# Turning the feed-forward's rows by DMA instead of on TensorE, in a two-layer hybrid encoder

### Which function is being tuned?

```python
h = rmsnorm(x, norm_mix_pre[l])
p = h @ w_in[l]
y_f = fourier_mix(fp)                       # 2-D DFT over sequence and group channels, real part
y_g = gla_bidirectional(h, qp, kp, vp, gp, af, ab, ...)   # chunks of 64, forward + backward scan
m = jnp.concatenate([y_f, y_g], axis=-1) @ w_out[l]
x = x + rmsnorm(m, norm_mix_post[l])
h2 = rmsnorm(x, norm_ffn_pre[l])
f = (jax.nn.silu(h2 @ w_ffn_gate[l]) * (h2 @ w_ffn_up[l])) @ w_ffn_down[l]    # width 2816
x = x + rmsnorm(f, norm_ffn_post[l])
```

### What does the change do?

In groups 1 to 7 of each layer TensorE's turns are gone. SyncE, after issuing the third weight pair of the group, waits for each normalised tile and for the last up matmul of the group before, and issues a transposing DMA straight into e_hTv. put_h then multiplies there in place. norm_x waits for the DMA to have read its buffer (two buffers), and the third down projection no longer waits for put_h. Group 0 is turned as before.

```diff
-            def turn_h(g, j):
-                tl = g * 4 + j
-                b = (4, 5, 0, 2)[j]
-                tp = bank[b].bitcast(BF16)
+            def turn_h(j):
+                tp = bank[(4, 5, 0, 2)[j]].bitcast(BF16)
                 if j >= 2:
-                    w.wait_ge(s_rt1, l, "d", tl)
-                elif g > 0:
-                    w.wait_ge(s_rt1, l, "f", tl - 4 - j)
-                w.wait_ge(s_hb, l, "e", tl)
+                    w.wait_ge(s_rt1, l, "d", j)
+                w.wait_ge(s_hb, l, "e", j)
...
-                if j == 2 and g + 1 < 8:
-                    w.wait_ge(s_hTe, l, g + 1, 1)
...
-                    turn_h(g + 1, 0)
-                    turn_h(g + 1, 1)
                 down(g, 1)
...
                 down(g, 2)
-                if nxt:
-                    turn_h(g + 1, 2)
-                    turn_h(g + 1, 3)
...
                 if tl >= 2:
-                    w.wait_ge(s_tr, l, "e", (tl - 2) // 4, (tl - 2) % 4)
+                    w.wait_ge(*((s_tr, l, tl - 2) if tl < 6 else (s_ht[(tl - 2) % 4], l, (tl - 2) // 4)))
...
             def put_h(g, j):
-                w.wait_ge(s_tr, l, "e", g, j)
-                if g > 0:
-                    w.wait_ge(s_up, l, (g - 1) * NF + NF - 1)
-                else:
+
+                place = e_hTv[:, :, tok(j)]
+                if g == 0:
+                    w.wait_ge(s_tr, l, j)
                     w.wait_ge(s_yts, l, 3)
                     w.wait_ge(s_ytg0, l)
-                e.tensor_tensor(out=e_hTv[:, :, j * 128:(j + 1) * 128], in0=bank[(4, 5, 0, 2)[j]].bitcast(BF16).rearrange("p (c t) -> p c t", c=8),
-                                in1=nwv[:, l, :].unsqueeze(2).to_broadcast([128, 8, 128]), op=ALU.mult).then_inc(*s_hTe(l, g, j))
+                    turned = bank[(4, 5, 0, 2)[j]].bitcast(BF16).rearrange("p (c t) -> p c t", c=8)
+                else:
+                    w.wait_ge(s_ht[j], l, g)
+                    turned = place
+                e.tensor_tensor(out=place, in0=turned, in1=nwv[:, l, :].unsqueeze(2).to_broadcast([128, 8, 128]), op=ALU.mult).then_inc(*s_hTe(l, g, j))
...
                 e.dma_start(out=guv[pr % 3], in_=gu_d[pr % NP]).then_inc(*s_gu[pr % 3](l, pr))
+                if n == 2 and g > 0:
+
+                    for j in range(4):
+                        w.wait_ge(s_hb, l, "e", g * 4 + j)
+                        w.wait_ge(s_up, l, g * NF - 1)
+                        e.dma_start_transpose(out=e_hTv[:, :, tok(j)], in_=r_hb[j % 2]).then_inc(*s_ht[j](l, g))
```

More of the change, by code:

```diff
@@ L294, in emit @@
     s_hT = dma_sigs("x_turned", 4)
-    s_hTe = sig("dve_hT")
+    s_ht, s_hTe = dma_sigs("h_turned", 4), sig("dve_hT")
     s_psA = sig("pe_proj")
@@ L688, in outproj @@
                 i.then_inc(*s_psD(l, tl))
-            def turn_h(g, j):
-                tl = g * 4 + j
-                b = (4, 5, 0, 2)[j]
-                tp = bank[b].bitcast(BF16)
+            def turn_h(j):
+                tp = bank[(4, 5, 0, 2)[j]].bitcast(BF16)
                 if j >= 2:
-                    w.wait_ge(s_rt1, l, "d", tl)
-                elif g > 0:
-                    w.wait_ge(s_rt1, l, "f", tl - 4 - j)
-                w.wait_ge(s_hb, l, "e", tl)
+                    w.wait_ge(s_rt1, l, "d", j)
+                w.wait_ge(s_hb, l, "e", j)
                 for c in range(8):
                     i = e.transpose(out=tp[:, c * 128:(c + 1) * 128], in_=r_hb[j % 2][:, c * 128:(c + 1) * 128], identity=identb)
-                i.then_inc(*s_tr(l, "e", g, j))
+                i.then_inc(*s_tr(l, j))
             def down(g, j):
@@ L723, in pe_prog @@
             for j in range(4):
-                turn_h(0, j)
+                turn_h(j)
             w.wait_ge(s_Ek, l, 1, 3)
```

### What did one profiled run look like?

The page is one execution under the profiler, slowest core; times in us unless marked ns, Lnnn a source line. Parts: engine busy times, 40 slices in busy tenths (PEclk is TensorE's granted clock), DMA queues, the critical chain, the costliest instruction groups (busy, mean ns, idle before and its releaser), DMA issues.

```text
span 3073.1 us, 44941 instructions; the slowest of 8 cores (3058.2 to 3073.1 us)
## 1 busy us (share of the span) xinstructions
PE 2872.0 (93%) x15154; PEld 1369.7 (45%) x15452; DVE 1479.4 (48%) x2538; ACT 1011.5 (33%) x1920; POOL 439.1 (14%) x662
## 2 busy tenths in 40 slices
PE   4899868999999999999989998699999999999997
PEld 2444434444444444444434443244444444444443
DVE  2566745444454445444245676544454544445421
ACT  2455523323232232313144545313233232323221
POOL 2333112010000101000033321210010101001000
PEclk9999988999999999999999999799999999999999
DMA  9999838452533434252569896493433425343331
GB/s 180 178 187 172 161 124 192 151 178 88 195 110 138 147 108 165 89 183 78 132 151 207 180 164 145 137 247 123 146 129 126 158 90 179 115 167 119 115 117 42
DMA packets 239790, 446.63 MB, mean 145 GB/s; under 512 B 84976, under 2 KB 168432, under 8 KB 216016
## 3 DMA queue, kind: packets, MB, share of 16 engines
q1 hardware_dynamic: 142368, 289.48, 30.0%
q0 software_dynamic: 94400, 153.74, 22.5%
q10 hardware_dynamic: 2800, 0.53, 0.2%
HBM read 401.46 MB, written 94.83 MB: 161 GB/s over the span
## 4 chain that ended last, share of the span: by engine, by line
PE 84%; DMA 4%; DVE 3%; issue 3%; POOL 2%; SPq 2%; ACT 1%; DVEq 0%; POOLq 0%; ACTq 0%; PEldq 0%
PE psum L738 20%; PE psum L712 20%; PE psum L745 20%; PE psum L461 7%; PE psum L687 7%; DMA arena<-c_dft 2%; PE psum L458 2%; DMA arena<-x 2%; SPq L1535 1%; PE psum L700 1%; PE psum L568 1%; PE psum L463 1%; PE psum L538 1%; PE psum L645 1%; PE psum L570 1%
## 5 line engine op out<-in xcount | busy, mean ns | idle before, releaser
L738 PE MATMUL psum<-arena 128*128 128x512 bf16 x2742 | 657.3, 380 | 13.5 <-ACT arena L824 9.7
L745 PE MATMUL psum<-arena 128*128 128x512 bf16 x2750 | 661.6, 380 | 3.5
L712 PE MATMUL psum<-arena 128*128 128x512 bf16 x2766 | 612.4, 379 | 4.9 <-DVE arena L1328 2.2
L1328 DVE TENSOR_TENSOR arena<-psum,arena 128x512 bf16<-128x512 f32 x352 | 243.5, 692 | 737.7 <-PE psum L745 737.7
L968 ACT ACTIVATE arena<-psum 128x512 bf16<-128x512 f32 x352 | 210.2, 597 | 983.3 <-PE psum L738 983.2
L745 PEld LDWEIGHTS psum<-arena 128*128 128x128 bf16 x2816 | 276.2, 98 | 334.8 <-issue 4.4
L712 PEld LDWEIGHTS psum<-arena 128*128 128x128 bf16 x2816 | 273.3, 98 | 328.0 <-issue 5.7
L738 PEld LDWEIGHTS psum<-arena 128*128 128x128 bf16 x2816 | 269.5, 98 | 302.5 <-issue 12.7
L461 PE MATMUL psum<-arena 128*128 128x512 bf16 x1491 | 349.7, 381 | 2.5 <-issue 0.2
L1019 DVE SCALAR_TENSOR_TENSOR arena<-psum,arena 128x1024 f32<-128x1024 f32 x128 | 164.2, 1283 | 331.7 <-ACT arena L794 269.8
L687 PE MATMUL psum<-arena 128*128 128x512 bf16 x994 | 232.8, 389 | 16.6 <-DVE arena L1019 12.3
(11 more groups left out here) (141 smaller groups left out, 2682.0 us busy)
## 6 DMA issues: line engine op xcount, KB each, us to landing
arena<-gu_d SPq DMA_DIRECT2D x176, 1024.0 KB, 5.5
arena<-x SPq DMA_DIRECT2D x32, 512.0 KB, 8.3
arena<-x POOLq DMA_DIRECT2D x32, 512.0 KB, 12.3
xb_d<-arena POOLq DMA_DIRECT2D x32, 512.0 KB, 3.0
arena<-xb_d POOLq DMA_DIRECT2D x32, 512.0 KB, 11.6
y<-arena POOLq DMA_DIRECT2D x32, 512.0 KB, 3.1
arena<-xb_d SPq DMA_DIRECT2D x28, 512.0 KB, 6.3
arena<-c_dft SPq DMA_DIRECT2D x12, 1024.0 KB, 15.9
```

The costliest lines, as they stand in the source:

```text
L712: i = e.matmul(bank[b0 + hf], lhsT=uTv[:, f, j * 128:(j + 1) * 128], rhs=wdv[:, f, hf * 512:(hf + 1) * 512], start=f == 0, stop=f == NF - 1)
L738: i = e.matmul(pg, lhsT=wv[:, 0, c, fs], rhs=e_hTv[:, c, :], start=c == 0, stop=c == 7)
L745: i = e.matmul(pu, lhsT=wv[:, 1, c, fs], rhs=e_hTv[:, c, :], start=c == 0, stop=c == 7)
L1328: e.tensor_tensor(out=uTv[:, f, :], in0=bank[1 + (f % 2) * 2], in1=r_sg[f % 2], op=ALU.mult).then_inc(*s_u(l, n))
```

### How fast was the old version?

| what | value |
|---|---|
| profiled execution, time | 3074.83 us |
| its span on the slowest core | 3073.1 us |
| TensorE busy | 2872.0 us (93%) |
| VectorE busy | 1479.4 us (48%) |
| ScalarE busy | 1011.5 us (33%) |
| mean granted TensorE clock, that core | 0.981 |
| chain that ended last, TensorE's share | 84% |
| chain, gate / down / up matmuls | 20% / 20% / 20% |

### What happened to the run time?

Run time went down by 0.69%.

The kernel takes 3053.05 us (median of 4 runs) against 3073.52 us. One of the four executions, 3585.24 us, ran with one die at a granted clock near 0.81; such executions count in no ratio here and in no median further down, and without it the median is 3051.1 us. The ratio to before is 0.9931 with a 95% interval of 0.9913 to 0.9949: 21 us faster, between 16 and 27.

The account below looks back on a forecast made before the run. The prediction took TensorE, busy 93% of the span, to bound the kernel. Removing 14 x 2.12 = 30 us of transposes from 3073.5 us, with nearly the whole gain kept, gave 3045 us, 8 times in 10 between 3036 and 3060.

Parts of the forecast that it names:

- The main cause: Feed-forward stage: TensorE, busy 93% of the span, loses two batches of 16 transposes at each of 14 group boundaries, 30 us.
- 2.12 us for a boundary: Each group boundary: two removed batches of transposes at 1.06 us each; 14 x 2.12 = 30 us over two layers.
- The transfer's latency: Added before the next group's first gate matmul: a transposing DMA, expected to fit, as projection rows landed after 9.3 us (median).
- 15.7 us of room: Last normalised tile (2922.39) to next gate matmul (2939.3 without transposes), less 1.2 us for the product: time left for the transfer.
- the first two turns: First two tiles are normalised before the first down projection ends, so their transfers should land ahead of VectorE's products.
- the attention loads: Loads queued behind the last transposing DMA start late, but are wanted only some groups of matmuls into the next group.
- The way to a slower kernel: Transfers landing near 21.7 us: each boundary waits 6 us, gives back 2.1, kernel about 3128 us; slower by over 0.2%: 0.07.

### Why the prediction held, and what its sum had wrong

**The main cause was as forecast.** The kernel became faster because 28 batches of 16 transposes, two at each of 14 group boundaries, left a TensorE that had hardly a gap in the last stage of a layer (busy for 1058.5 of 1065.3 us on the slowest core of the kernel before). From the first gate matmul to the last down matmul, the two last stages shrank by 24.4 us together. Doing the same transposes twice in the kernel before lengthened them by 25.4 us, and dropping the transposing DMAs from the kernel after left them where the change had put them (1052.7 and 1052.9 us against 1052.8 and 1052.7). So the gain is the transposes' time on TensorE, and their replacement is free. The direction, and 3053.05 us within the range of 3036 to 3060, came out.

**One term was mis-sized: 2.12 us for a boundary.** The prediction took the length that the profile gives for two stretches of 16 transposes, 1.06 us each, and multiplied by 14 to 30 us. From its first start to the start of the next matmul a batch takes 0.89 us; the last boundary shrank from 53.59 to 51.80 us, and 14 x 1.79 = 25 us meets the measured 24.4. The length of a merged stretch counts the last matmul's 219 ns record in full, although the next matmul starts after 56 ns of it (0.89 / 16). The Trainium skill, in "TensorE: Matmul & The Clock Gate", section "Back-to-back issue gap", gives 128/2.4 + 2.5 ns, about 56, as the isolated gap of a 128-column matmul at full clock, and about 81 ns for a stream in which every matmul has its weight load. The trace agrees with the first figure (0.89 us / 16 = 55.6 ns), and not with the second, although each of these transposes has its weight load.

**The rest of the miss is no larger than the noise.** The forecast was 3045 us, 8 below the result of 3053.05: its sum gives 3044, and with 24.4 us in place of 29.7 it would have given 3049. The other 4 us can't be placed; the interval for the kernel's gain, 16 to 27 us, holds 24.4. The parts of the kernel that the change doesn't touch differ from core to core and from run to run: the part ahead of the first gate matmul from 463.8 to 485.1 us over the 40 cores of five profiled executions, the part between the two stages from 434.0 to 453.2. And the time is that of the slowest core, 9 to 12 us above the mean core in three executions of the kernel after, 7 to 25 in eleven of the kernel before.

**The transfer's latency was over-estimated, on the harmless side.** The prediction allowed 9.3 us for a transposing DMA to land, the median of those that run in the projection, and counted 15.7 us of room. Here they landed in 3.1 us, at most 4.8 on the slowest core, and at the last boundary the last product was done 11.3 us before it was needed. That the first two turns would land ahead of VectorE's products was right: on no core did VectorE sit idle for one of the 56 transfers. So was that the attention loads, now queued behind the last turn, would come in time, since the stage is as long in the kernel that leaves the turns out.

**The way to a slower kernel was real, and under-priced.** The prediction said that if the turns landed after 21.7 us, with 15.7 us of room, each boundary would wait 6 us, and the kernel would take about 3128 us. With the last turn of every group done seven times over, so that it landed some 24.2 us after its first issue, TensorE waited 8.16 us at the last boundary, where that room gives 8.5, and 4.8 to 6.9 us at the other thirteen, 85.7 us in all on the slowest core. So the wait and the room were right at the boundary that the prediction had read; that the mean wait is 6.1 us too, at a later landing, is chance. Left out was the clock: behind each wait TensorE came back at a granted clock of 0.50 to 0.55, and its first 16 matmuls took 29.7 us more over the 14 boundaries than the 3.45 us each that they take without a wait. Waits and slow starts, 115 us, are nearly all of the 118 us by which that core's two stages are longer than the mean of the kernel after. The kernel took 3163.98 us.

### What carries over to other kernels?

Where TensorE runs with hardly a gap, price what you take off it from the start of the removed stretch to the start of what follows, not by the stretch's length; for a short batch of small matmuls the tail was a sixth of it. A transposing DMA replaced TensorE's turn at no cost here, where the matmul that needs the rows was further away than the transfer plus its product; count that room at the boundary, since a turn that overran it cost the wait and about a third more in clock. For a change of a few tens of microseconds on 8 cores, compare the stage on every core: here a stage's length agreed within 2.3 us over the cores of an execution, before as after, while the time of the kernel after moved by 9 from one execution to the next.

### What was not expected of the hardware?

- The same kind of transfer (128 x 1024 bf16, SBUF to SBUF) landed in 3.1 us in the median in the feed-forward stage and in 9.3 us in the stages with the projection; no run here separated the reason.
- 16 transposes, each with its own weight load, ran at 55.6 ns from one start to the next, at a granted clock of 1.00 in the stretch around them.
- After an idle stretch of 8.16 us, the granted clock was 0.50 for the next 3.4 us and 0.84 over the 2 us behind it. After each of thirteen others on that core, of 4.8 to 6.9 us, it was 0.50 to 0.55 over the next 3 us.
